# Decoder step with GLA, mLSTM and expert retrieval: the cut between the mixer's second and third part, and the pause in the rows

## The edit

The second cut moves from chunk 5 to chunk 4: the parts of the mixer hold 2, 2 and 4 chunks instead of 2, 3 and 3. The 64 slots without U rows move from tile 2 to tile 4, which is now the first tile of the last part. Everything else follows from these two constants: the second part has 8 steps (a step is one chunk of one head) over slots 34 to 194 instead of 12 over 34 to 258; the third has 16 over slots 269 to 514 instead of 12 over 364 to 642.

```diff
-CUTS = (C0, 5, CHUNKS)
+CUTS = (C0, 4, CHUNKS)
...
-DELAYS = {C0: 64}
+DELAYS = {4: 64}
 U_AT = [n * SLOTS + sum(d for at, d in DELAYS.items() if at <= n) for n in range(CHUNKS)]
 V_AT = [at + SLOTS for at in U_AT]
```

## The program it belongs to

```python
def _trunk(x, ...):
    h = _rmsnorm(x, norm1_g[li])
    mix, sg, sc, sn, sm, sv = _mixer(h, ...)      # GLA and mLSTM, 4 heads each, state carried over the tokens
    x = x + mix
    x = x + _peer(_rmsnorm(x, norm2_g[li]), peer_wq[li], peer_subkeys[li], peer_u[li], peer_v[li])
    ...
    y = _rmsnorm(x, final_g)

def _peer(h, wq, subkeys, u_tab, v_tab):
        ...
        q = (xb @ wq).reshape(TOKEN_BLOCK, PEER_HEADS, 2, PEER_DQ // 2)
        s = jnp.einsum('thcd,ckd->thck', q, subkeys)
        sv, si = lax.top_k(s, PEER_TOPK)
        ...                                        # the best 16 of 16 x 16 sums, for each head
        g = jax.nn.softmax(top_v.astype(jnp.float32), axis=-1).astype(xb.dtype)
        u = u_tab[eidx]
        a = jax.nn.gelu(jnp.einsum('td,thkd->thk', xb, u), approximate=False)
        v = v_tab[eidx]
        return jnp.einsum('thk,thkd->td', g * a, v)
```

## Where the time went without the edit

| | |
|---|---|
| median of 3 runs | 4502.59 us (4500.95 to 4512.59) |
| profiled execution, its span | 4501.18 us, 4499.2 us |
| TensorE matmul busy | 3301.0 us (73%) |
| VectorE busy | 2687.3 us (60%) |
| GpSimd busy (issue of the gathers) | 2272.3 us (51%) |
| ScalarE busy | 742.9 us (17%) |
| moved by DMA | 1357.66 MB, mean 302 GB/s |
| chain that ended last | DMA 22%, GpSimd 16%, TensorE 16%, VectorE 13%, issue 9% |

### Its profile

One profiled execution on the slowest core, in us unless ns is written; L12 is line 12 of the kernel. 1 busy time (PEld: TensorE's weight loads), 2 busy tenths in 40 slices (PEclk: granted clock), 3 DMA queues, 4 the chain that ended last, 5 costly groups with the idle time before them and its releaser, 6 DMA issues.

```text
span 4499.2 us, 37784 instructions
## 1 busy us (share of the span) xinstructions
PE 3301.0 (73%) x11519; PEld 1426.7 (32%) x11519; DVE 2687.3 (60%) x7502; ACT 742.9 (17%) x1489; POOL 2272.3 (51%) x2122
## 2 busy tenths in 40 slices
PE   5698889676688895987578677848666667666676
PEld 4343344443343342543233233314121212100011
DVE  4434444279876763264887767756666675666900
ACT  2121121111233331101222222211000000000000
POOL 0000000044465562475467566647777777777764
PEclk7798899787898997988789889968888887777799
DMA  4241351397899997899799999989999999999998
GB/s 156 67 142 55 127 162 68 145 316 238 296 340 333 366 350 279 287 380 355 272 333 361 364 349 361 376 312 381 377 404 409 385 390 378 398 407 370 364 331 286
DMA packets 504602, 1357.66 MB, mean 302 GB/s; under 512 B 73008, under 2 KB 199528, under 8 KB 501352
## 3 DMA queue, kind: packets, MB, share of 16 engines
q0 software_dynamic: 308768, 1129.45, 67.3%
q1 hardware_dynamic: 195656, 226.06, 14.9%
HBM read 1306.07 MB, written 49.25 MB: 301 GB/s over the span
## 4 chain that ended last, share of the span: by engine, by line
DMA 22%; POOL 16%; PE 16%; DVE 13%; issue 9%; SPq 4%; ACT 1%; DVEq 0%; ACTq 0%; POOLq 0%
DMA c_vb<-in_peer_v,c_idxT 11%; DMA c_ub<-in_peer_u,c_idx 10%; POOL c_vb L2149 8%; POOL c_ub L2149 8%; PE c_pj L2258 5%; PE c_acc L2322 5%; DVE c_ub L2705 4%; SPq L2040 3%; PE c_pj L2194 2%; PE c_pW L2219 2%; DVE c_extra L2738 1%; DMA scores_d<-c_extra 0%; DMA c_scores<-scores_d 0%; DMA c_extra<-in_ml_norm_g 0%; PE c_pZ L2285 0%
## 5 line engine op out<-in xcount | busy, mean ns | idle before, releaser
L2705 DVE CUSTOM_DVE_ANT_0 c_ub<-c_ub,c_h 128x1024 f32<-128x1024 f32 x1024 | 1239.0, 1223 | 788.9 <-DMA c_ub<-in_peer_u,c_idx 782.9
L2322 PE MATMUL c_acc<-c_vb,c_Z 128*32 128x512 f32 x4096 | 1132.6, 734 | 528.9 <-DMA c_vb<-in_peer_v,c_idxT 518.0
L2149 POOL DMA_INDIRECT c_ub<-in_peer_u,c_idx x1024 | 1117.3, 1091 | 784.8 <-DVE c_a L2705 454.8
L2149 POOL DMA_INDIRECT c_vb<-in_peer_v,c_idxT x1024 | 1098.1, 1072 | 640.0 <-PE c_acc L2322 372.0
L2258 PE MATMUL c_pj<-weights,c_extra 128*128 128x512 f32 (+1 forms) x1920 | 812.4, 578 | 92.9 <-issue 49.4
L2322 PEld LDWEIGHTS c_acc<-c_vb,c_Z 128*32 128x32 f32 x4096 | 188.3, 120 | 1348.4 <-DMA c_vb<-in_peer_v,c_idxT 1016.2
L2258 PEld LDWEIGHTS c_pj<-weights,c_extra 128*128 128x128 f32 x1920 | 379.3, 201 | 511.6 <-issue 485.5
L835 PE MATMUL b_pj<-weights,b_hcB 128*128 128x512 f32 (+1 forms) x640 | 276.0, 589 | 1.1 <-ACT b_s_v L1075 1.1
L489 POOL DMA_DIRECT2D weights<-in_w_in x40 | 36.5, 924 | 449.8 <-PE b_pj L835 435.6
L2219 PE MATMUL c_pW<-weights,c_extra 128*128 128x256 f32 (+1 forms) x720 | 180.3, 400 | 6.8 <-ACT c_extra L2360 6.8
L2194 PE MATMUL c_pj<-weights,c_extra 128*128 128x512 f32 x256 | 126.1, 646 | 62.5 <-issue 46.1
(11 more groups left out here) (437 smaller groups left out, 3554.8 us busy)
## 6 DMA issues: line engine op xcount, KB each, us to landing
weights<-in_w_in SPq DMA_DIRECT2D x64, 1024.0 KB, 25.6
weights<-in_w_in POOLq DMA_DIRECT2D x32, 1024.0 KB, 8.0
c_ub<-in_peer_u,c_idx POOLq DMA_INDIRECT x1024, 6.7
c_vb<-in_peer_v,c_idxT POOLq DMA_INDIRECT x1024, 6.6
c_extra<-hT_d SPq DMA_DIRECT2D x24, 512.0 KB, 7.2
weights<-in_peer_wq SPq DMA_DIRECT2D x2, 5120.0 KB, 22.2
c_extra<-in_peer_wq SPq DMA_DIRECT2D x3, 3072.0 KB, 13.7
b_s_C<-in_state_mlstm_c SPq DMA_DIRECT2D x8, 1024.0 KB, 12.9
```

The source lines that it names most:

```text
L2149: nc.gpsimd.indirect_dma_start(out=out, out_offset=None, in_=io[table], in_offset=bass.IndirectOffsetOnAxis(ap=at, axis=0)).then_inc(loade ...
L2322: last = nc.tensor.matmul(acc[half][j * SUB:(j + 1) * SUB, :], Z[:, lo:lo + SUB], vb[:, turn % RV, half * 512:(half + 1) * 512], start=(s ...
L2705: nc.vector.tensor_tensor_reduce(ub[:, turn % RU, :], ub[:, turn % RU, :], h2[:, b, :], 1.0, 0.0, ALU.mult, ALU.add, a[:, b, k:k + 1]).the ...
```

## Measured

Slower: a run takes 0.63% more time than it did.

| | before | after |
|---|---|---|
| median (6 runs each, same chip) | 4511.00 us (4500.95 to 4519.61) | 4537.98 us (4528.27 to 4547.96) |
| ratio | | 1.0063, 95% interval 1.0042 to 1.0085 |
| profiled execution, its span | 4501.18 us, 4499.2 us | 4528.27 us, 4526.3 us |

The account below looks back on a forecast made before the run. The prediction took DMA to bound the kernel once both kinds of rows run; handovers cancelling, 14 us more idle DMA in U rows alone and 10 us in the third part gave 24 us, to about 4524 us, range 4475 to 4575 us.

Parts of the forecast that it names:

- the DMA engines were to bound the kernel: Wherever U and V rows run together, in mixer steps as in plain scoring, the DMA share was to be 0.96 to 1.01.
- the two handovers change places and cancel: Behind the second and third mixer parts: idle DMA of 50 and 18 us was to swap places, the sum unchanged.
- the strongest rival: Later handover: despite the pause, idles near 18 us instead of 50, saving 32 us; 4480 us; faster by over 0.3%: chance 0.26.
- the U rows alone would idle 14 us more behind the last part: Stretch without V rows, about 128 us: without mixer loads it was to idle 0.37, 48 us, instead of 35 us.
- the third part would idle 10 us more: Third mixer part: 16 steps at 59 us, 944 us, were to idle 19 us, where 850 us idled 9.

## Review

### Why the prediction was right in sum and wrong in most of its terms

The kernel became slower by 0.63% (4511.00 to 4537.98 us), and 4524 us (24 us more than about 4500) with a range of 4475 to 4575 us had been forecast. The sum was added up from idle DMA, one minus the share of a stretch, times its length. That frame holds: bytes and work are the same, and the idle DMA counted by stage is 186 us before and 217 after, against spans of 4499.2 and 4526.3 us. What it rested on does not hold everywhere: the DMA engines were to bound the kernel, at a share of 0.96 to 1.01, wherever both kinds of rows run together (U rows, which VectorE reads, and V rows, which TensorE reads). In the new third mixer part they run together for 920 us at 0.93.

**Main cause.** The third mixer part now holds 16 steps (one chunk of one head each) instead of 12, in 245 slots instead of 278, and its pace is set by the engines that work through the steps in order, TensorE first (busy 773 of 920 us there). Its DMA engines idle 64 us; before, they idled 6 us in the 620 us of that part in which both kinds of rows ran. TensorE waited 7.5 us for V rows there, and 46 us in the 620 before: the rows now wait for the steps. This is shown by a pair of runs: with half of the projection matmuls of this part left out, the changed kernel took 4489.9 us and the kernel before 4496.4 us. The gap of 28 us was gone, with all loads, pauses and handovers in place, and TensorE again waited 46 us for V rows in the changed kernel. Late weight loads are not the cause: with most of the part's weight loads for heads 1 to 3 left out, the kernel before fell by 1.1% and the changed one by 0.8%, and a gap of 41 us was left. The clock is not the cause either: the granted clock was 0.92 in the third part after and 0.89 before.

**That the two handovers change places and cancel: right.** A handover is the stretch behind a mixer part in which the scoring weights are loaded and the first tile is scored; the pause is the 64 slots without U rows. Without a pause a handover idled 17 us (before, behind the third part) and 19 us (after, behind the second); in the pause it idled 50 us in both kernels. With this the strongest rival fell away, in which the later handover stays near 18 us in spite of the pause and the kernel becomes faster.

**That the U rows alone would idle 14 us more behind the last part: wrong.** They idled 33 us before and 28 after. I took the 247 GB/s of a stretch beside mixer steps as what U rows reach, and supposed that without mixer loads it would still be slow for as long. The 14 us were the difference of two measures of that one stretch: its DMA share of 0.73 was the idle time before, its rate of 247 out of 395 GB/s the idle time after. Free of mixer steps the first 50 us of that stretch ran at 265 GB/s, and the whole stretch took 140 us at a share of 0.80.

**That the third part would idle 10 us more: right in direction, mis-sized.** It idled 58 us more (64 against 6). The step that failed is reading a share of 0.98 at 59 us a step from the second part of the kernel before and carrying it over to the 16 steps. The pace carried over well (57.5 us a step), the share did not: in the second part, 1300 to 1700 us, 356 GB/s for 59 us are 21.0 MB a step; in the new third part 332 GB/s for 57.5 us are 19.1 MB. Each head's weights are now loaded for four steps instead of three, and the slots give each step 14.8 rows of each table (236 over 16 steps) where it had 15.7 (106 over 6.8 steps). At a pace that the steps set, fewer bytes a step are idle time. That second part already ran at such a pace: in its last 390 us TensorE waited only 0.6 us for V rows.

**What was left out: the second part becomes lighter.** With 8 steps instead of 12 it idles 26 us instead of 50. Most of that lies before 1300 us, where few V rows run yet: 24 us idle instead of 43. The prediction had no term for it; it had read the part's share from 1300 us on. So the forecast of 24 us came out near the 28 measured by luck: the third part lost 48 us more than forecast, the second gained 24 that were left out, and the U rows alone gained 5 where 14 were to be lost.

**The two halves of the change.** With the cut moved alone the kernel took 4609.7 us (one run), 108 us above the kernel before: the 16 steps then have 181 slots, 64 of them without V rows, and the DMA idles 189 us in them. With the pause moved alone it took 4507.7 us (one run), no more than the runs of the kernel before spread. So the cut is what costs, and the pause in its new place gives most of it back: it lengthens the third part from 181 to 245 slots.

**What stays open.** With half of the projections left out, the new third part still idled 36 us, while TensorE was busy for only 597 of 890 us. TensorE's longest wait there, 107 us, was for VectorE's results within a step. With the cut moved alone, the gathers waited longer for VectorE (276 us of 800) than for TensorE (154 us). That the dense steps of the third part cost the 28 us is shown; how much of their pace is TensorE's own work, how much the chain between VectorE, ScalarE and TensorE within a step, and how much the order of the work was not taken apart. That the pause moved alone would cost next to nothing was not expected either: about 4538 us or more had been forecast for that run.

### What to carry to other kernels

When a schedule moves work between stages that share a saturated resource, compare two paces for each stage: the bytes it has to move at the rate that the trace shows, and its steps at the pace that the engines reach; the longer one wins, and what the other resource idles is lost. A stage at 0.98 that runs at the engines' pace has no room left, and its share cannot be carried over to a stage with fewer bytes a step. Two constants that set one schedule should be tried alone as well as together: here one cost 108 us, the other nothing that stands out of the spread (one run each), and both 28 us.

### What the runs showed of the hardware

The gathers and loads ran at 391 GB/s for 1060 us at a share of 1.00. The Trainium skill's "DMA: Bandwidth & Descriptors" (Where 436 GB/s comes from) puts the limit between HBM and SBUF at about 358 GB/s for a core; the measurement decides, and it lies above. Its "Perfetto Trace Analysis" (Roofline) says that a single active core can pull more than that share, up to about 435 GB/s from its 16 DMA engines, and this trace agrees.

A pause in one of two row streams is cheap or dear by what runs beside it: V rows alone idled the DMA 50 us in 200 beside a handover, and 10 us in 130 beside mixer steps, in the run with the pause moved alone.
